# A hybrid state-space block on eight cores: moving a copy, a scaling and a set of projection units to other places in their engines' order

### What is the reference?

```python
u = rmsnorm(h, norm1_w)
z, xbc, dt_raw, g_lru, x_lru = jnp.split(u @ w_in, IN_SPLITS, axis=-1)
y_ssd = ssd_mixer(z, xbc, dt_raw, ...)       # causal conv, chunked scan, 16 heads
# recurrent mixer (rglru)
xr = causal_dwconv(x_lru, conv_w, conv_b)
r = sigmoid(blockdiag(xr, wa) + ba);  i = sigmoid(blockdiag(xr, wx) + bx)
log_a = -8.0 * r * softplus(-lam)
hs = scan(a=exp(log_a), u=sqrt(-expm1(2 * log_a)) * (i * xr))   # h = a*h + u
y_lru = rmsnorm(gelu(g_lru) * hs, norm_w)
h = h + concat([y_ssd, y_lru]) @ w_out
u = rmsnorm(h, norm2_w)
h = h + (silu(u @ w_gate) * (u @ w_up)) @ w_down
out = rmsnorm(h, final_norm_w)[:, N_META:]
```

### What does the change do?

In the first stage x units stand behind the transposes, spread 2, 1, 2, 1 over four tiles; odd tiles are copied to `uT` by VectorE and even ones by ScalarE, with a semaphore each. The norm weight is loaded ahead of the token tiles, and the load of the B and C weights waits until two tiles are scaled. In the recurrent mixer each copy of x stands one product earlier. The final scaling of a tile stands behind the next tile's sum of squares.

```diff
+        XAT = [[] for _ in range(17)]
+        for gi in range(1, 4):
+            for j in range(6):
+                XAT[4 * gi + 1 + (0, 0, 1, 2, 2, 3)[j]].append((gi - 1) * 6 + j)
+        XAT[16].extend(range(18, NX))
+        def uT_count(tiles):
+            return (tiles + 1) // 2, tiles // 2
...
+            sp.dma_start(out=nw1_bc, ...).then_inc(s_nw1, 16)
             load_x(0)
             load_x(1)
-            sp.dma_start(out=nw1_bc, ...).then_inc(s_nw1, 16)
...
             load_xw(0)
-            pool.dma_start(out=w_bc, ...).then_inc(s_wbc, 16)
...
             pool.memset(ap=pre[:, :, 0:3], constant=0.0).then_inc(s_prepad, 1)
+            pool.wait_ge(s_ub, 2)
+            pool.dma_start(out=w_bc, ...).then_inc(s_wbc, 16)
...
-                    pe.wait_ge(s_uT, 4 * gi + 1)
+                    pe.wait_ge(s_uT, uT_count(4 * gi + 1)[0])
+                    pe.wait_ge(s_uTd, uT_count(4 * gi + 1)[1])
...
                 if i >= 2:
-                    pe.wait_ge(s_uT, i - 1)
+                    pe.wait_ge(s_uTd if i % 2 else s_uT, i // 2)
...
-            nxt = 0
             for i in range(17):
-                for _ in range(2):
-                    if x_ready(nxt, i):
-                        x_unit(nxt)
-                        nxt += 1
                 transposes(i)
-            while nxt < NX:
-                x_unit(nxt)
-                nxt += 1
+                for u in XAT[i]:
+                    x_unit(u)
...
+            def uT_copy(i):
+                dve.wait_ge(s_tp1, i + 1)
+                dve.tensor_copy(out=uT[:, :, toff(i): toff(i) + 128], in_=Pb[7].rearrange("p (k m) -> p k m", k=8)).then_inc(s_uTd, 1)
+            for i in range(18):
+                if i < 17:
+                    apply1(i)
+                if i % 2 == 0 and i >= 2:
+                    uT_copy(i - 1)
+                if i >= 1:
+                    for u in XAT[i - 1]:
+                        pre_unit(u)
...
                 if p < 8:
                     lru_ib(k)
+                if p < 7:
+                    lru_xr(k + 2)
                 if p >= 1:
                     lru_scan(k - 1)
                 if p < 8:
                     lru_ib(k + 1)
                 if p < 7:
-                    lru_xr(k + 2)
+                    lru_xr(k + 3)
                 if p >= 1:
                     lru_ysq(k - 2)
-                if p < 7:
-                    lru_xr(k + 3)
-                if p >= 1:
                     lru_ysq(k - 1)
...
+            def final_scale(ti):
+                dve.wait_ge(s_rsf, ti + 1)
+                dve.scalar_tensor_tensor(out=h1[:, ti, :], in0=h1[:, ti, :], scalar=stat[:, 2, ti:ti + 1], in1=nwf_bc, ...).then_inc(s_of, 1)
...
-                            dve.wait_ge(s_rsf, ti + 1)
-                            dve.scalar_tensor_tensor(out=h1[:, ti, :], in0=h1[:, ti, :], scalar=stat[:, 2, ti:ti + 1], in1=nwf_bc, ...).then_inc(s_of, 1)
+                            if ti >= 1:
+                                final_scale(ti - 1)
+            final_scale(15)
...
-                act.wait_ge(s_tp1, i + 1)
-                act.activation(out=uT[...], in_=Pb[6 + i % 2]..., func=AF.Copy).then_inc(s_uT, 1)
+                if i % 2 == 0:
+                    act.wait_ge(s_tp1, i + 1)
+                    act.activation(out=uT[...], in_=Pb[6]..., func=AF.Copy).then_inc(s_uT, 1)
```

More of the change, by code:

```diff
@@ L233, in build @@
         s_tp1 = sem("norm1_transposed")
-        s_uT = sem("uT_written")
+        s_uT = sem("uT_written_act")
+        s_uTd = sem("uT_written_dve")
         s_xmm = sem("inproj_x_mm")
@@ L339, in build @@
         NX = len(XU)
-        def x_ready(u, i):
-            return u < NX and i > 4 * (XU[u][1] if XU[u] else 4)
+        XAT = [[] for _ in range(17)]
[5 more added lines that the diff above has]
+            return (tiles + 1) // 2, tiles // 2
         CGRP = [list(range(c0, min(17, c0 + 4))) for c0 in range(0, 17, 4)]
@@ L407, in load_x @@
                 sp.dma_start(out=xts[i % 4][:tn(i)], in_=srcd).then_inc(s_x[i % 4], 16)
+            sp.dma_start(out=nw1_bc, in_=norm1_w[0:1, :].partition_broadcast(128)).then_inc(s_nw1, 16)
             load_x(0)
             load_x(1)
-            sp.dma_start(out=nw1_bc, in_=norm1_w[0:1, :].partition_broadcast(128)).then_inc(s_nw1, 16)
             load_x(2)
@@ L474, in _ @@
             load_xw(0)
-            pool.dma_start(out=w_bc, in_=w_in[:, C_B:C_B + 512].rearrange("(kc p) n -> p kc n", p=128)).then_inc(s_wbc, 16)
             pool.memset(ap=ones_bf[:], constant=1.0).then_inc(s_pool_const, 1)
@@ L487, in _ @@
             pool.memset(ap=pre[:, :, 0:3], constant=0.0).then_inc(s_prepad, 1)
+            pool.wait_ge(s_ub, 2)
+            pool.dma_start(out=w_bc, in_=w_in[:, C_B:C_B + 512].rearrange("(kc p) n -> p kc n", p=128)).then_inc(s_wbc, 16)
             pool.dma_start(out=wdt, in_=w_in[:, C_DT:C_DT + 16].rearrange("(kc p) n -> p kc n", p=128)).then_inc(s_k[6], 16)
@@ L1360, in _ @@
             apply2(15)
+            def final_scale(ti):
+                dve.wait_ge(s_rsf, ti + 1)
+                dve.scalar_tensor_tensor(out=h1[:, ti, :], in0=h1[:, ti, :], scalar=stat[:, 2, ti:ti + 1], in1=nwf_bc, op0=ALU.mult,
+                                         op1=ALU.mult).then_inc(s_of, 1)
             dve.wait_ge(s_olmm, 32)
@@ L1389, in _ @@
                                                      accum_out=stat[:, 0, ti:ti + 1]).then_inc(s_ssf, 1)
-                            dve.wait_ge(s_rsf, ti + 1)
-                            dve.scalar_tensor_tensor(out=h1[:, ti, :], in0=h1[:, ti, :], scalar=stat[:, 2, ti:ti + 1], in1=nwf_bc, op0=ALU.mult,
-                                                     op1=ALU.mult).then_inc(s_of, 1)
+                            if ti >= 1:
+                                final_scale(ti - 1)
+            final_scale(15)
         @block.scalar
@@ L1418, in _ @@
                 n = tn(i)
-                act.wait_ge(s_tp1, i + 1)
-                act.activation(out=uT[:, :, toff(i): toff(i) + n], in_=Pb[6 + i % 2].rearrange("p (k m) -> p k m", k=8)[:, :, 0:n],
-                               func=AF.Copy).then_inc(s_uT, 1)
+                if i % 2 == 0:
+                    act.wait_ge(s_tp1, i + 1)
+                    act.activation(out=uT[:, :, toff(i): toff(i) + n], in_=Pb[6].rearrange("p (k m) -> p k m", k=8)[:, :, 0:n],
+                                   func=AF.Copy).then_inc(s_uT, 1)
             def z_silu(g, i, bk):
```

### What does the profiler show before the change?

One profiled execution on the slowest core, in us unless ns is written; L12 is line 12 of the kernel. 1 busy time (PEld: TensorE's weight loads), 2 busy tenths in 40 slices (PEclk: granted clock), 3 DMA queues, 4 the chain that ended last, 5 costly groups with the idle time before them and its releaser, 6 DMA issues.

```text
span 1259.0 us, 18800 instructions; the slowest of 8 cores (1250.9 to 1259.0 us)
## 1 busy us (share of the span) xinstructions
PE 1119.8 (89%) x6236; PEld 539.7 (43%) x6354; DVE 594.6 (47%) x796; ACT 479.3 (38%) x842; POOL 307.4 (24%) x281
## 2 busy tenths in 40 slices
PE   2889989999999997877659999999999999989985
PEld 1336455544555453333224444444444444434432
DVE  3543267711677401788845554333333333334555
ACT  5535656655466545777812333011111110112121
POOL 9600068700678320556620000000000000000000
PEclk9889989999899999788879999999999999999888
DMA  9543200002111590000037517402600270001111
GB/s 203 137 67 35 35 1 2 2 1 31 21 19 19 88 182 1 0 1 1 1 100 144 131 37 98 70 1 32 95 1 1 39 113 1 1 17 51 67 67 67
DMA packets 41660, 62.22 MB, mean 49 GB/s; under 512 B 5456, under 2 KB 31056, under 8 KB 41568
## 3 DMA queue, kind: packets, MB, share of 16 engines
q0 software_dynamic: 29920, 28.87, 17.3%
q1 hardware_dynamic: 11648, 32.14, 8.3%
HBM read 81.49 MB, written 8.39 MB: 71 GB/s over the span
## 4 chain that ended last, share of the span: by engine, by line
PE 81%; DVE 6%; issue 6%; ACT 4%; DMA 2%; POOL 1%; DVEq 0%; ACTq 0%; SPq 0%; POOLq 0%
PE P L1041 12%; PE P L1049 12%; PE P L1065 12%; PE P L751 5%; PE P L974 4%; PE P L903 4%; PE P L983 4%; PE P L657 4%; PE P L650 4%; PE P L735 3%; PE P L770 3%; PE P L936 2%; DVE arena L1296 2%; PE P L945 1%; DMA arena<-x 1%
## 5 line engine op out<-in xcount | busy, mean ns | idle before, releaser
L1065 PE MATMUL P<-arena 128*128 128x512 bf16 x690 | 167.3, 397 | 16.3 <-DVE arena L1383 15.0
L1621 ACT ACTIVATE arena<-P 128x512 f32<-128x512 f32 x88 | 52.2, 597 | 334.6 <-PE P L1041 334.6
L1375 DVE TENSOR_TENSOR arena<-arena,P 128x512 bf16<-128x512 f32 x88 | 60.2, 687 | 225.9 <-PE P L1049 221.1
L1049 PE MATMUL P<-arena 128*128 128x512 bf16 x689 | 165.0, 379 | 0.8
L1041 PE MATMUL P<-arena 128*128 128x512 bf16 x690 | 164.9, 379 | 0.7
L1065 PEld LDWEIGHTS P<-arena 128*128 128x128 bf16 x704 | 67.6, 101 | 113.3 <-issue 53.0
L1383 DVE TENSOR_TENSOR arena<-arena,P 128x512 f32<-128x512 f32 x128 | 87.1, 686 | 56.2 <-PE P L1065 56.1
L1049 PEld LDWEIGHTS P<-arena 128*128 128x128 bf16 x704 | 68.8, 98 | 83.1
L1041 PEld LDWEIGHTS P<-arena 128*128 128x128 bf16 x704 | 68.6, 98 | 82.6 <-issue 0.8
L618 POOL DMA_DIRECT2D arena<-w_gate x4 | 3.7, 918 | 346.5 <-PE P L1065 225.6
L936 PE MATMUL P<-arena 128*128 128x512 bf16 x122 | 39.7, 477 | 35.6 <-DVE arena L1279 34.3
(11 more groups left out here) (194 smaller groups left out, 1751.0 us busy)
## 6 DMA issues: line engine op xcount, KB each, us to landing
arena<-x SPq DMA_DIRECT2D x32, 512.0 KB, 6.4
out<-arena SPq DMA_DIRECT2D x16, 512.0 KB, 2.7
arena<-w_in POOLq DMA_DIRECT2D x12, 512.0 KB, 9.4
arena<-w_out SPq DMA_DIRECT2D x8, 512.0 KB, 8.0
arena<-w_in POOLq DMA_DIRECT2D x3, 1024.0 KB, 17.0
arena<-w_gate POOLq DMA_DIRECT2D x2, 1536.0 KB, 16.9
arena<-w_up POOLq DMA_DIRECT2D x2, 1536.0 KB, 25.1
arena<-w_down POOLq DMA_DIRECT2D x2, 1536.0 KB, 33.2
```

Source lines behind the costliest of these rows:

```text
L1049: mm = pe.matmul(P[bu][:, :], lhsT=wus[sl][:, kc, f * 128:(f + 1) * 128], rhs=u2T[:, kc, tg * 512:(tg + 1) * 512], start=kc == 0, stop=kc ...
L1065: mm = pe.matmul(P[4 + dh][:, :], lhsT=hb[:, f, j * 128:(j + 1) * 128], rhs=wds[sl][:, f, dh * 512:(dh + 1) * 512], start=f == 0, stop=f = ...
L1375: dve.tensor_tensor(out=hb[:, f, :], in0=sgb[step % 2], in1=P[2 + step % 2][:, :], op=ALU.mult).then_inc(s_hf, 1)
```

### How fast was the old version?

| part of the profile | value |
|---|---|
| time, median of 3 runs | 1258.57 us |
| profiled execution: its own time, span of its slowest core | 1260.57 us, 1259.0 us |
| busy: TensorE, VectorE, ScalarE, GpSimd | 1119.8, 594.6, 479.3, 307.4 us |
| chain that ended last: TensorE, VectorE, "issue", ScalarE | 81%, 6%, 6%, 4% |
| idle of TensorE before the convolution (L936), 122 matmuls | 35.6 us, 34.3 of it ended by L1279 |
| idle of TensorE before the down projection (L1065) | 16.3 us, 15.0 of it ended by L1383 |
| idle of TensorE before x units (L650) | 7.4 us, 7.0 of it ended by L1420 |

### What did the forecast say?

TensorE was taken as busy 89% of the span, so only its waits could pay: 10 (norm) + 2 (start) + 4 (mixer) + 10 (end) = 26 us, taken down to 25, giving 1234 us, range 1223 to 1245.

### Faster or slower?

The edit saved 2.8% of the run time.

The kernel after took 1225.35 us (median of 4 runs, 1224.02 to 1226.34) and the kernel before, on the same chip, 1260.24 us. The ratio is 0.9723, 95% interval 0.9700 to 0.9747: 35 us, 2.8%, faster. Some executions on this chip are slower because the cores of one die show a lower granted clock; every time and ratio in this document leaves them out, and every row shown is of a core at the usual clock. The profiled execution's slowest core spans 1223.6 us, and it is the same core, core 6, as before.

A forecast was written before the change was run, and what follows sets the result against it.

The forecast's parts named there:

- All three places named: Where TensorE waits: input norm, 10 us plus 2 us at the start; recurrent mixer, 4 us; end, 10 us.
- 2.5 us in each of four token groups: End, final scaling one tile behind: scaling waits for nothing, saving 10 us in all.
- VectorE's work on a tile would still exceed TensorE's: End: VectorE's four operations a tile, about 4 us, exceed TensorE's 2.7 us for 12 matmuls.
- the lower clock behind TensorE's 4 us wait: End: after waiting 4.00 us TensorE takes 7.65 us for 23 matmuls that need about 5.2.
- The term of 10 us: Input norm: units behind every transpose and half the copies off ScalarE cover most of about 15 us.
- comes close to pacing the tiles: Input norm: VectorE, with eight more copies of about a microsecond, nearly sets the pace, so 10 us is counted.
- may bring 2 us: Start: norm weight loaded first and B/C weights loaded later may save 2 us.
- GpSimd idles for ScalarE's sake only 1.25 us per pair: Recurrent mixer: little of TensorE's wait is given back, about 0.6 us for each of seven pairs, 4 us.
- most of the 3 us a pair: Recurrent mixer: convolution and tanh start some 3 us earlier per pair, but VectorE and GpSimd hold each other up on SBUF operands.

### Why the forecast had the direction and fell short in size

The forecast was 1234 us, 1223 to 1245; the kernel took 1225.35 us. All three places named gained, and each more than it was priced at: 35 us in place of 25. The time lies near the lower end of the range, since all three places were priced too low.

The main cause of the measured outcome: two waits were covered. At the end VectorE no longer stands still for ScalarE's factor: putting the final scaling one tile behind, with nothing else changed, brought 17 us (ratio 0.9863). In the first stage TensorE has projection matmuls to do while a tile is scaled and copied: that stage's edits alone brought 13.6 us (0.9892). The mixer's copies alone brought 8.7 us (0.9931).

The end. The term that was mis-sized was "2.5 us in each of four token groups". The mechanism was right, as was the remark that VectorE's work on a tile would still exceed TensorE's. But the gain should have been read off VectorE's chain: a tile took 5.9, 5.6 and 4.6 us from square to square, since VectorE stood still while ScalarE worked out the factor (1.97 us in a group's first tile, 0.69 us in each of the others), and 3.8 us afterwards. The trace shows 3.6 to 4.9 us less in a group, 16.2 us in all. The prediction named the lower clock behind TensorE's 4 us wait, 23 matmuls in 7.65 us, as part of the loss. It was a small part: with TensorE kept busy through that wait, and the scaling left where it was, the matmuls ran at full pace and the kernel gained 3 us (0.9976), because VectorE still waited for ScalarE in every tile.

The first stage. The term of 10 us, out of about 15 us of waits and slow matmuls, rested on the step that VectorE, "with eight more copies of about a microsecond, comes close to pacing the tiles". It did not: a copy took 0.69 us on VectorE (1.02 on ScalarE), VectorE was busy for 34 of the 51 us between the first x unit and the last, and TensorE was idle there for 1.2 us, where it had been for 11.7 of 68.6. Nearly all of the waiting went, and with it some 7 us of matmuls at the lower clock. In the median of the cores the stretch shrank from 67.0 to 51.0 us. Who copies had no part in it that can be seen: with units behind the transposes and all copies left on ScalarE the kernel took 1247.95 us, against 1248.40 with half of them on VectorE. Most of the gain is the units' place: with half the copies on VectorE and the loads left as before, 8 us of it stayed (1251.87 us, 0.9935). No run had the units' place by itself.

The start. That the moved loads "may bring 2 us" had the wrong sign for the first unit: it came at 29.3 us in the median, against 27.4 before. The norm weight went ahead of the first tiles, so the meta tokens landed later (ScalarE began at 7.07 us instead of 3.18 on core 6), the first scaling came at 10.20 us instead of 9.97, and the fifth tile's load, which waits for that scaling, was no earlier. Against this stands the wait for weights at the fifth unit, 1.3 to 3.6 us on most cores with the loads left as before, which the moved loads removed on most cores. In sum the kernel with the first stage's edits alone was faster with the moved loads than without (0.9892 against 0.9935), but the intervals touch, and the traces show about one of these 5 us; whether the 2 us came is open.

The recurrent mixer. The step was that GpSimd idles for ScalarE's sake only 1.25 us per pair and that half of it, 0.6 us, is won. Twice that was won: a pair fell from 17.2 to 16.0 us, 7.6 us from the first scan to the last. That most of the 3 us a pair by which the copy was put earlier would not be won held, and for the reason given: VectorE's scan grew from 2.34 to 4.44 us where it met GpSimd's products. The Trainium skill, SBUF — State Buffer, section Who interferes with whom, says that a VectorE instruction with two SBUF inputs contends with a GpSimd instruction that reads SBUF, over a port pair that only one of them holds at a time, while one with at most one SBUF input, outside the modes that use both ports, does not contend; the trace agrees, with the scan's 4.44 us, and with the copy out of PSUM at 1.28 us under GpSimd as without it.

What was not foreseen: the gate projection, whose code did not change, took 62.6 to 64.3 us on four of the eight cores after the change (61.0 on the others; before, 61.0 and on one core 62.7), on core 6 at a granted clock of 0.95 in place of 1.00. This took back 3.4 us on the slowest core. With the first stage's edits alone it took 64.3 to 64.4 us on five cores, and with all copies on ScalarE besides 62.7 us on one; each is one profiled execution, and what lowers the clock there was not tried.

### What carries over to other kernels?

Where two engines hand a tile back and forth, price a reordering by the interval at which the slower engine starts the same instruction on successive tiles, and subtract what it waits for; at this kernel's end TensorE's waits, and the lower clock behind them, were mostly consequences. Independent matmuls right behind each transpose cover the waits of the whole chain that feeds the next one; here it then mattered little which engine did the copy. Where VectorE and GpSimd both work on SBUF operands, expect part of what a better order saves in waits to come back as longer instructions, as GpSimd's 57.1 us in place of 50.4 for five pairs did here.

### What did the runs show of the hardware?

- Behind a wait of 4.00 us, 23 matmuls took 7.65 us: the granted clock was 0.50 (1.2 GHz) in the first 5.05 us and 0.99 in the rest. Behind waits of 1.77 and 1.05 us (granted clock 1.00), and behind the same wait filled with 16 matmuls, 11 or 12 took 2.54 to 2.75 us. TensorE's busy time at the end was 10 us longer before the change than after, and filling the wait saved 3 us.
- VectorE copied 128 x 1024 bf16 out of PSUM in 0.69 us, ScalarE in 1.02 us.
- A scan of 128 x 1024 f32 took 2.34 us on VectorE by itself and up to 4.45 us with GpSimd at work; GpSimd's pair of products took 4.66 us before and 5.56 us after, where VectorE's squares (L1311) ran at the same time.
